# TensorE's planned order: a chain's matmul that is due shortly behind the next product piece goes first

## What was changed

`ordered` now compares the stages not by the time at which they can start but by a due time. For a stage on TensorE that is no product piece, the due time is 0.2 us ahead of its start; for all others it is the start itself. The stage that is taken still begins at its start, and in the plan TensorE is idle until then. It holds for both hybrid layers and for the third block.

```diff
+HOLD = 0.2
+
+
 def ordered(chains, needs, engine_of, micros, hop):
...
             start = max([free.get(engine_of(e), 0.0)] + [ended[b] + hop for b in before])
-            if best is None or start < best[0] - 1e-9:
-                best = (start, n, e)
-        start, n, e = best
+            due = start - (HOLD if engine_of(e) == "pe" and e[0] != "mm" else 0.0)
+            if best is None or due < best[0] - 1e-9:
+                best = (due, start, n, e)
+        due, start, n, e = best
         free[engine_of(e)] = ended[e] = start + micros(e)
```

## The program it belongs to

```python
def hybrid_layer(x, ...):
    h = rmsnorm(x, pre_mix_g)
    proj = h @ w_in
    y_a = deltanet_branch(dn_q, dn_k, dn_v, dn_z, dn_b, dn_a, ...) @ w_up_dn
    y_b = swa_sink_branch(sw_q, sw_k, sw_v, positions, sw_sinks) @ w_up_sw
    mix = (jax.nn.sigmoid(gate_a) * y_a + jax.nn.sigmoid(gate_b) * y_b) @ w_o
    x = x + rmsnorm(mix, post_mix_g)
    h2 = rmsnorm(x, pre_mlp_g)
    ff = jnp.square(jax.nn.relu(h2 @ w_ff1)) @ w_ff2
    return x + rmsnorm(ff, post_mlp_g)

def reference(x, ...):
    x = first_block(x, ...)            # hybrid_layer, twice
    return second_block(x, ...)
```

## Baseline

| | |
|---|---|
| median of 3 runs | 2406.57 us (2405.77 to 2411.68) |
| profiled execution | 2409.68 us, span 2407.9 us |
| TensorE matmul busy | 2343.6 us, 97% |
| TensorE weight load busy | 1891.1 us, 79% |
| VectorE busy | 1256.6 us, 52% |
| GpSimd busy | 1148.7 us, 48% |
| ScalarE busy | 1073.1 us, 45% |
| granted TensorE clock, mean | 0.992 |

### Its profile

One profiled execution on the slowest core, in us unless ns is written; L12 is line 12 of the kernel. 1 busy time (PEld: TensorE's weight loads), 2 busy tenths in 40 slices (PEclk: granted clock), 3 DMA queues, 4 the chain that ended last, 5 costly groups with the idle time before them and its releaser, 6 DMA issues.

```text
span 2407.9 us, 33566 instructions
## 1 busy us (share of the span) xinstructions
PE 2343.6 (97%) x13052; PEld 1891.1 (79%) x13052; DVE 1256.6 (52%) x2464; ACT 1073.1 (45%) x2287; POOL 1148.7 (48%) x844
## 2 busy tenths in 40 slices
PE   8999899999999999999999999999999999999998
PEld 6777777778888888877878777788877888777886
DVE  5877864663441111278777546634496511565152
ACT  6566543443343323255666434443532332434442
POOL 3343334334666556543333333356665564634464
PEclk9999999999999999999999999999999999989999
DMA  4111112222322222321111121223224333353322
GB/s 151 62 62 54 45 53 70 71 71 79 97 79 96 96 97 96 100 68 62 54 53 62 49 76 62 71 83 112 70 98 135 126 105 97 111 179 124 98 94 79
DMA packets 76510, 207.31 MB, mean 86 GB/s; under 512 B 16704, under 2 KB 27712, under 8 KB 75840
## 3 DMA queue, kind: packets, MB, share of 16 engines
q1 hardware_dynamic: 76352, 205.18, 26.4%
HBM read 194.66 MB, written 10.49 MB: 85 GB/s over the span
## 4 chain that ended last, share of the span: by engine, by line
PE 82%; DVE 10%; ACT 3%; POOL 2%; issue 1%; DMA 0%; SPq 0%; DVEq 0%; ACTq 0%
PE ps L987 23%; PE ps L989 22%; PE ps L988 22%; PE ps L2015 1%; PE ps L1943 1%; PE ps L2027 1%; PE ps L1966 1%; POOL wL L941 1%; PE ps L1962 1%; DVE ctw L1205 1%; PE ps L2021 1%; DVE ctmp L1205 1%; ACT prob L1468 1%; ACT wH L934 1%; PE ps L1992 1%
## 5 line engine op out<-in xcount | busy, mean ns | idle before, releaser
L941 POOL TENSOR_TENSOR wL<-raw,wH 128x512 fp32r<-128x512 f32 x660 | 903.2, 1390 | 1047.6 <-ACT wH L934 1047.3
L934 ACT ACTIVATE wH<-raw 128x512 fp32r<-128x512 f32 x660 | 379.5, 623 | 727.2 <-PE ps L989 723.6
L987 PE MATMUL ps<-hH,wH 128*128 128x512 f32 x1584 | 654.5, 413 | 1.7 <-POOL wL L941 1.7
L989 PE MATMUL ps<-hH,wL 128*128 128x512 f32 x1584 | 621.7, 392 | 0.0
L988 PE MATMUL ps<-hL,wH 128*128 128x512 f32 x1584 | 620.3, 392 | 0.0
L987 PEld LDWEIGHTS ps<-hH,wH 128*128 128x128 f32 x1584 | 299.2, 189 | 67.0 <-issue 9.1
L989 PEld LDWEIGHTS ps<-hH,wL 128*128 128x128 f32 x1584 | 298.7, 189 | 65.4
L988 PEld LDWEIGHTS ps<-hL,wH 128*128 128x128 f32 x1584 | 299.7, 189 | 51.1 <-issue 0.7
L987 PE MATMUL ps<-OH,wH 128*128 128x512 f32 x576 | 227.6, 395 | 6.9 <-POOL OL L2097 2.4
L989 PE MATMUL ps<-OH,wL 128*128 128x512 f32 x576 | 224.4, 390 | 0.0
L988 PE MATMUL ps<-OL,wH 128*128 128x512 f32 x576 | 224.4, 390 | 0.0
(11 more groups left out here) (430 smaller groups left out, 3441.5 us busy)
## 6 DMA issues: line engine op xcount, KB each, us to landing
raw<-w SPq DMA_DIRECT2D x345, 512.0 KB, 3.3
mats<-matsD SPq DMA_DIRECT2D x4, 1408.0 KB, 6.8
x<-xT SPq DMA_DIRECT2D x8, 256.0 KB, 6.3
matsD<-Cd SPq DMA_DIRECT2D x8, 256.0 KB, 2.6
matsD<-wide SPq DMA_DIRECT2D x4, 512.0 KB, 3.4
mats<-lagsD SPq DMA_DIRECT2D x32, 64.0 KB, 5.7
outT<-acc SPq DMA_DIRECT2D x8, 256.0 KB, 2.2
matsD<-tab SPq DMA_DIRECT2D x8, 128.0 KB, 1.9
```

Of the source, the lines that this page charges most:

```text
L934: act.activation(weights_at(slot)[0][:, k, :], raw[:, n % RAW, k, :], ACT.Copy).then_inc(high_done, 1)
L941: pool.tensor_tensor(low[:, k, :], raw[:, n % RAW, k, :], high[:, k, :].bitcast(F32), ALU.subtract).then_inc(low_done, 1)
L987: pe.matmul(out, wh, rH[:, t, :], start=(t == 0), stop=False)
L989: mm = pe.matmul(out, wl, rH[:, t, :], start=False, stop=(t == depth - 1))
```

## Forecast, written ahead of the run

TensorE was taken as the bound, busy for 2343.6 of 2407.9 us. From 2406.6 us, a 3 us gain in idle time and a 3.5 us cost of standing stages gave about 2407 us, no change; range 2397 to 2419 us.

## On the chip

New time over old: 1.0052, so slower.

The change makes the kernel slower: 2420.95 us median (2418.24 to 2424.53, 6 runs) against 2406.44 us (2405.77 to 2414.78, 6 runs), a ratio of 1.0052 with a 95% interval of 1.0038 to 1.0065. The profiled execution took 2421.08 us, its span is 2419.3 us. The helper's new lines move every line of the kernel by 4, so L987 of before is L991 here.

The account below looks back on a forecast made before the run.

Parts of the forecast that it names:

- the 3 and 3.5 us of the prediction's sum: Gain of 3 us from idle time in the stretches with chains, and 3.5 us lost to moved stages that stand.
- TensorE bounds the kernel: Whole kernel: TensorE busy 2343.6 of 2407.9 us; order changes only standing and switching, the latter staying within a microsecond or two.
- A third of the chains' stages, about 175, move one piece earlier: Three layers: 0.2 us allowed against a 0.64 us piece moves about 175 of some 565 TensorE stages one piece earlier.
- A piece takes about 1.2 us: Product pieces: three matmuls of 390 to 413 ns, twice the plan's length, so TensorE will seldom really stand for late results.
- Earlier chain matmuls gain 3 us: Stretches 120 to 360 and 1080 to 1320 us: earlier chain matmuls win back idle time, 3 us.
- A tenth of the moved stages stands for 0.2 us, 3.5 us: Stretches with chains, VectorE 73 to 80% busy: one moved stage in ten really stands 0.2 us, costing 3.5 us.
- The strongest way to the slower side: VectorE falls behind its planned order and all 175 moved stages stand about 0.1 us: 17 us more, 2424 us.

## Afterwards

### Why the prediction was wrong

The prediction was no change, 2407 us, with a range of 2397 to 2419 us. The kernel came out slower clear of noise, by 0.52% (0.38 to 0.65%). Its median of 2420.95 us lies 2 us above the range, and the ratio puts it at the range's edge (2406.44 x 1.0052 = 2419.0 us). That it came so near is luck: a gain of about 15 us and losses of some 28 us, all far from the 3 and 3.5 us of the prediction's sum, nearly cancel.

**The main cause** is two losses that the prediction had no term for, 12.5 to 18 us in the attention and 10 to 15 us in the third block, which a gain of 15 us in the delta rule covers only in part. Taken one after the other the steps add up to the 12.5 us of the ratio (-15 + 12.5 + 15, or -15 + 10 + 18, rounded); each is a difference of two measured ratios and uncertain by some 4 to 7 us.

- *The third block's scan, 10 to 15 us, in good part by the clock.* With the change in the two hybrid layers alone the kernel took 2408.05 us, ratio 0.9989; adding the third block gave 1.0052, that is 0.0063 or 15 us more. Without the attention's stages the same step is 0.9977 against 0.9937, 10 us. The granted clock over all runs goes from a mean of 0.9941 to 0.9895. What that costs is seen in the kernel before itself: its runs at a mean clock of 0.994 took 2405.4 us in the median, those at 0.989 2413.9 us, 1.7 us for each 0.001. So an estimate of 8 us go by the clock (0.9941 - 0.9895). In the profiled executions the scan's two halves ran at 0.77 and 0.80 with the change. With the third block's old order they ran at 1.00 and 1.00 with the change in the hybrid layers, at 1.00 and 0.85 with it on all but the attention's stages there, and at 0.85 and 0.96 in the kernel before. From the last filler matmul ahead of it to the last norm the third block took 318.8 to 326.3 us in these three, and 330.1 to 334.3 us in three with the new order.

  TensorE's order alone can do this much. Joining the four output stages of each section in the kernel before, with nothing else changed, gave 1.0042, and the clock fell from 0.9908 to 0.9866. It is not the only way to it. The changed kernel with a piece put back between all stages and the sections nearer together (10 product pieces between inputs and outputs in place of 14) gave 1.0075 at 0.9868, although TensorE's waits there also rose from 3 to 6 us. Parting the outputs again at the price of nearer sections (11 pieces) did not help, 1.0049 at 0.9882. Joining the input stages alone cost no clock, 1.0003 at 0.9936. In the change itself the outputs are joined and the sections a little nearer.

  The Trainium skill, TensorE: Matmul & The Clock Gate, section "What's actually happening", says that the clock depends on how busy the array has recently been. The traces agree as far as they go: in the first layer of the kernel before, 10.4 us at a clock of 0.51 followed 6 us in which TensorE was busy for 3.4 us. Which of the two, joined outputs or nearness, counts more in the change, what the new orders of the other engines add, and the rest of the 10 to 15 us beyond the clock, stay open.
- *The windowed attention, 12.5 to 18 us, mostly by a collision.* The attention's score, transpose and product matmuls moved up to 9 pieces earlier, and VectorE's multiply of the probabilities came to run beside GpSimd's subtraction that makes the low halves of the weights. A 128x512 multiply that takes 0.69 us alone took 1.22 us in the median and up to 1.78 us, and TensorE's transposes waited 14.2 us in place of 1.6, of this 10.9 us behind that multiply. With most of GpSimd's subtractions left out in that stretch and every order kept, these 10.9 us went and 2.2 us were left, behind a 128x1024 multiply that was not slowed and that the earlier places brought too near. With the attention's stages back in their places the waits were 1.6 us and the kernel took 2407.02 us. The Trainium skill, SBUF — State Buffer, section "SBUF: two separate sides", says that VectorE and GpSimd share a port pair, which the one that starts first holds for the whole instruction. The trace agrees: a multiply of 1.75 us ended 0.5 us behind the pair of subtractions that had begun before it.
- *The delta rule, a gain of 15 us (9 to 21).* With the hold on its stages alone (and on the few small ones beside them) the kernel took 2396.18 us, ratio 0.9937. TensorE's two waits of 2.8 and 2.6 us in the first layer went, and with them 10.2 us at half clock that had followed them, which cost about 5 us. In all, TensorE's waits in the profiled execution fell from 56.3 to 48.2 us. In the traces the two hybrid layers end 7 to 10 us earlier; the rest of the gain, and why the third block's scan with its order unchanged ran at another clock, are not explained.

Point by point:

- *TensorE bounds the kernel, and a new order can only change how long it stands and what switching costs.* Half right. Switching did not move (412 against 413 ns). But the clock was missing as a third term. It stood at nothing in the sum and took an estimate of 8 us in the third block. The step failed although the kernel before had shown the clock below 1, 0.96 from 240 to 360 us and 0.93 in the scan:

```profile
2100.00:2200.00 100.00, 96.78 (x582) 77.88 (x581) 66.57 (x116) 38.26 (x61) 42.84 (x31) 0.93 0.54 165
```

- *A third of the chains' stages, about 175, move one piece earlier.* Wrong. In the planned orders 518 of 566 stand earlier, the delta rule's inversion and scan by 8 to 12 pieces in the mean, the attention's by up to 9 and the third block's scan by up to 21. In the plan a stage that is taken earlier brings all that hang on it forward, and with it what each stage runs beside.
- *A piece takes about 1.2 us, the plan's 0.64 us is half as long, so a result that the plan calls late has mostly been there.* Wrong. Three durations of 390 ns were added, and they overlap. A window of the kernel before with hardly anything but products shows how often a matmul starts:

```profile
720.00:840.00 120.00, 120.00 (x531) 99.34 (x531) 15.22 (x22) 41.54 (x72) 73.72 (x59) 1.00 0.30 97
```

  531 in 120 us is one in 0.226 us and a piece in 0.68 us. The plan's 0.64 us is close to what was measured, its slack is small, and a step that takes a microsecond more than planned is felt at once, as in the attention.
- *Earlier chain matmuls gain 3 us.* Right in sign and place, too small by a factor of five: 15 us were measured. Waits alone fell by 8 us, and the clock after them was not counted.
- *A tenth of the moved stages stands for 0.2 us, 3.5 us.* Wrong in kind. The waits that rose by much were those of one stage, the attention's transposes: 20 in place of 6, by 12.6 us, and mostly because GpSimd held VectorE up.
- *The strongest way to the slower side is VectorE behind its order, 2424 us.* The time came near to it by another way. VectorE was the one waited for in the attention, but it was slowed by GpSimd in one stage and stood for 12.6 us and not in 175 places, and the third block's loss was not a wait for VectorE at all.

### What to carry to other kernels

When a fixed order is planned, compare the assumed length of a piece with the spacing of starts in the trace, never with the durations of pipelined matmuls. A change of order has to be read stretch by stretch on all engines: here one rule won 15 us in one chain and lost 12.5 to 18 and 10 to 15 us in two others, and applied to the first alone it makes the kernel 0.6% faster. Look at the granted clock after a change of order, also where TensorE's waits stay the same: taking the wide products out from between small matmuls cost 0.4% here, and putting them back in one place at the price of another did not help. And look at what VectorE's critical operation runs beside on GpSimd.

### What was not expected of the hardware

- The mean granted clock differs between runs of one and the same kernel, from 0.988 to 0.994 over 42 runs of the kernel before, and the time follows it: 2414.7 and 2415.8 us at 0.988, 2403.8 to 2406.0 us at 0.994. Of a difference of half a per cent between two orders, a good part can be clock.
- Joining 48 small matmuls in each of four places, with no work added, costs nearly as much (1.0042, 1.0026 to 1.0057) as the whole change does.
- A tiny VectorE operation is held up by GpSimd as a long one is: in the kernel before a `TENSOR_SCALAR` on 128x4 elements took 1.22 us, where its median is 0.16 us, beside a subtraction that had begun 0.1 us earlier. It cost nothing there, as nobody waited. The timeline of the kernel before:

```profile
449.97 2.55 POOL L941 TENSOR_TENSOR wL<-raw,wH 128x512 fp32r<-128x512 f32 x2 [5.09 <-ACT wH L934]
450.07 1.22 DVE L1720 TENSOR_SCALAR small<-small 128x4 f32<-128x4 f32 x1
```
